# Index weights behind the input, memory turned later: the start of a two-layer encoder

## What was changed

SyncE issues the three first weight pieces right behind the input, and the memory, the norm rows and the gain behind those. The input is turned into four PSUM banks and is split straight out of them, without the scaling by ones and zeros. TensorE turns the memory and the norm rows at step `WI`, after `KI` and `QI0`, where it stood before `KI`. GpSimd issues its small loads after it has made its constants, and copies layer 0's keys to the second half of the partitions before it deals with the table. The diff, shortened:

```diff
...
                                                        stage[:, 1024:1280])
-        rows_g, rows_b = PT[0:6 * KT, 0:P], PT[0:6 * KT, P:2 * P]
+        rows_g, rows_b = stage[0:6 * KT, 1280:1280 + P], stage[0:6 * KT, 1408:1408 + P]
         TURN = [PT[:, 1024 + 512 * k:1536 + 512 * k] for k in range(4)]
...
             return ap.rearrange("p (t n) -> p t n", t=KT // 2)
+        def first_bank(k):
+            return PS[:, (6, 7, 5, 0)[k], :]
         def by_rows(ap):
...
                 sp.dma_start(N[:, b, :], x[0, b * P:(b + 1) * P, :]).then_inc(s_x, 16)
-            sp.wait_ge(rows_blank, 1)
-            for i, (gg, bb) in enumerate([(ln3_g, ln3_b), (ln1_g, ln1_b), (ln2_g, ln2_b)]):
-                r = i * 2 * KT
-                first, layers = (KT, 1) if i == 0 else (0, DEPTH)
-                for rows, src in ((rows_g, gg), (rows_b, bb)):
-                    sp.dma_start(rows[r + first:r + 2 * KT, :],
-                                 src[0:layers, :].rearrange("l (t p) -> (l t) p", p=P)).then_inc(s_rows, 16)
-            sp.dma_start(stage_gain[0:DEPTH, :], diff_norm_g).then_inc(s_rows, 16)
+            def small_rows():
+                for b in range(TB):
+                    sp.dma_start(E[:, b * D:(b + 1) * D], mem[0, b * P:(b + 1) * P, :]).then_inc(s_mem, 16)
+                sp.wait_ge(rows_blank, 1)
+                for i, (gg, bb) in enumerate([(ln3_g, ln3_b), (ln1_g, ln1_b), (ln2_g, ln2_b)]):
+                    r = i * 2 * KT
+                    first, layers = (KT, 1) if i == 0 else (0, DEPTH)
+                    for rows, src in ((rows_g, gg), (rows_b, bb)):
+                        sp.dma_start(rows[r + first:r + 2 * KT, :],
+                                     src[0:layers, :].rearrange("l (t p) -> (l t) p", p=P)).then_inc(s_rows, 16)
+                sp.dma_start(stage_gain[0:DEPTH, :], diff_norm_g).then_inc(s_rows, 16)
             def load(slot, dst, src):
...
                     g = FIRST[layer] + i
-                    if g == 2:
-                        for b in range(TB):
-                            sp.dma_start(E[:, b * D:(b + 1) * D], mem[0, b * P:(b + 1) * P, :]).then_inc(s_mem, 16)
+                    if g == SLOTS:
+                        small_rows()
                     if g >= SLOTS:
...
                             pattern=[[-1, P]], channel_multiplier=1).then_inc(iden_ready, 1)
-            pool.dma_start(table, rel_rows).then_inc(s_table, 16)
-            for i, q in enumerate((lam_q1, lam_k1, lam_q2, lam_k2)):
-                pool.dma_start(stage_lam[:, i * 128:(i + 1) * 128],
-                               q.rearrange("l d -> (l d)").partition_broadcast(P)).then_inc(s_lam, 16)
-            pool.dma_start(router[:], moe_router[0].rearrange("(t p) n -> p t n", p=P)).then_inc(s_router, 16)
             o.link(g.memset(flip8[:], 0.0))
...
             g.memset(top8[:], 0.0).then_inc(pool_done, 1)
+            pool.dma_start(table, rel_rows).then_inc(s_table, 16)
+            for i, q in enumerate((lam_q1, lam_k1, lam_q2, lam_k2)):
+                pool.dma_start(stage_lam[:, i * 128:(i + 1) * 128],
+                               q.rearrange("l d -> (l d)").partition_broadcast(P)).then_inc(s_lam, 16)
+            pool.dma_start(router[:], moe_router[0].rearrange("(t p) n -> p t n", p=P)).then_inc(s_router, 16)
+            def second_keys(layer):
+                tile_taken["v"].wait(pool, layer, TAKEN["v"].index("KI") + 1)
+                pool.dma_start(QK[D_IDX:2 * D_IDX, M_KI, :], QK[0:D_IDX, M_KI, :]).then_inc(s_keys, 16)
+            second_keys(0)
             pool.wait_ge(tail_done, 1)
...
                 pool.dma_start(HK[:, 1], far[layer]).then_inc(hankel_loaded.sem, 16)
-                tile_taken["v"].wait(pool, layer, TAKEN["v"].index("KI") + 1)
-                pool.dma_start(QK[D_IDX:2 * D_IDX, M_KI, :], QK[0:D_IDX, M_KI, :]).then_inc(s_keys, 16)
+                if layer > 0:
+                    second_keys(layer)
                 for i, (gg, bb) in enumerate(lns):
...
             pe.wait_ge(iden_ready, 1)
-            pe.wait_ge(s_rows, 16 * 7)
-            turn(PS[:, 0, 0:6 * KT], rows_g, 6 * KT)
-            turn(PS[:, 0, 64:64 + 6 * KT], rows_b, 6 * KT)
-            turn(PS[:, 0, 128:128 + DEPTH], stage_gain[0:DEPTH, :], DEPTH).then_inc(columns_ready, 1)
             pe.wait_ge(s_x, 16 * TB)
+            def turn_columns():
+                pe.wait_ge(s_rows, 16 * 7)
+                turn(PS[:, 0, 0:6 * KT], rows_g, 6 * KT)
+                turn(PS[:, 0, 64:64 + 6 * KT], rows_b, 6 * KT)
+                turn(PS[:, 0, 128:128 + DEPTH], stage_gain[0:DEPTH, :], DEPTH).then_inc(columns_ready, 1)
             def turn_memory():
...
             def turned_rows(name, layer):
-                bank = begin(name, layer)
                 k = int(name[2])
+                bank = first_bank(k) if name[:2] == "HT" and layer == 0 else begin(name, layer)
                 for b in range(TB):
...
                 elif name == "KI":
+                    project_small(g, layer)
+                elif name == "WI":
                     if layer == 0:
                         turn_memory()
-                    project_small(g, layer)
-                elif name == "WI":
+                        turn_columns()
                     head_weights(layer)
...
             split(0)
-            act.wait_ge(columns_done, 3)
             def memory():
...
                 last.then_inc(mem_hi, 1)
+                act.wait_ge(columns_done, 3)
+            def first_rows():
+                for k in range(KT // 2):
+                    tile_ready.wait(act, 0, TILE_AT[f"HT{k}"] + 1)
+                    high(turned_places(f"HT{k}")[0], first_bank(k)).then_inc(part_hi.sem, 1)
+                act.sem_inc(tile_taken["a"].sem, 2)
             def lambdas():
...
                         if name[:2] in NORM_ROW:
-                            if name[2] == "0":
+                            if name == "HT0" and layer == 0:
+                                first_rows()
+                                split(1)
+                            elif name[2] == "0" and (name[1], layer) != ("T", 0):
                                 turned(name[:2], layer)
-                                if name == "HT0" and layer == 0:
-                                    split(1)
-                                    memory()
+                        elif (name, layer) == ("WI", 0):
+                            memory()
                         elif step[2] == "a":
...
                 last.then_inc(lo_done, 1)
-            dve.wait_ge(columns_ready, 1)
-            v.tensor_copy(LG[:].rearrange("p r t -> p (r t)"), PS[:, 0, 0:6 * KT]).then_inc(columns_done, 1)
-            v.tensor_copy(LB[:].rearrange("p r t -> p (r t)"), PS[:, 0, 64:64 + 6 * KT]).then_inc(columns_done, 1)
-            for l in range(DEPTH):
-                last = v.tensor_scalar(gain[:, l:l + 1], PS[:, 0, 128 + l:129 + l], 1.0 - lam_inits[l], None, ALU.mult)
-            last.then_inc(columns_done, 1)
             split(0)
-            dve.wait_ge(columns_done, 3)
+            def columns_out():
+                dve.wait_ge(columns_ready, 1)
+                v.tensor_copy(LG[:].rearrange("p r t -> p (r t)"), PS[:, 0, 0:6 * KT]).then_inc(columns_done, 1)
+                v.tensor_copy(LB[:].rearrange("p r t -> p (r t)"), PS[:, 0, 64:64 + 6 * KT]).then_inc(columns_done, 1)
+                for l in range(DEPTH):
+                    last = v.tensor_scalar(gain[:, l:l + 1], PS[:, 0, 128 + l:129 + l], 1.0 - lam_inits[l], None, ALU.mult)
+                last.then_inc(columns_done, 1)
+                dve.wait_ge(columns_done, 3)
+            def first_rows():
+                for k in range(KT // 2):
+                    part_hi.wait(dve, 0, PARTED.index(f"HT{k}") + 1)
+                    hi, lo = turned_places(f"HT{k}")
+                    low(lo, first_bank(k), hi).then_inc(turned_lo.sem, 1)
+                dve.sem_inc(tile_taken["v"].sem, 2)
             lsum = lam_work[:, 0:2 * DEPTH].rearrange("p (i l) -> p i l", l=DEPTH)
...
             def tables():
+                columns_out()
                 dve.wait_ge(mem_hi, 1)
...
                         if name[:2] in NORM_ROW:
-                            if name[2] == "0":
+                            if name == "HT0" and layer == 0:
+                                first_rows()
+                                split(1)
+                            elif name[2] == "0" and (name[1], layer) != ("T", 0):
                                 turned(name[:2], layer)
-                                if name == "HT0" and layer == 0:
-                                    split(1)
-                                    tables()
+                        elif (name, layer) == ("WI", 0):
+                            take(name, layer)
+                            tables()
                         elif name == "QI1" and layer > 0:
```

## The computation

```python
h = x                                        # 256 x 1024, float32
for l in range(DEPTH):                       # two layers
    mix = _hybrid_mixer(h, w_in[l], ...)     # proj = h @ w_in, split into the parts of three attentions
    h = _layer_norm(ALPHA * h + mix, ln1_g[l], ln1_b[l])
    xa = _mem_cross_attention(h, mem, xattn_wq[l], xattn_wk[l], xattn_wv[l], xattn_wo[l])
    h = _layer_norm(ALPHA * h + xa, ln2_g[l], ln2_b[l])
    f = _swiglu(h, ...) if l % 2 == 0 else _moe(h, ...)   # layer 1: 8 experts, the best 2 of each row
    h = _layer_norm(ALPHA * h + f, ln3_g[l], ln3_b[l])
# one of the three attentions picks 64 keys a row by an index score:
dots = einsum('bqhd,bsd->bqhs', qi, ki) * D_IDX ** -0.5    # qi: 8 heads, ki: one key of 64
isc = einsum('bqhs,bqh->bqs', relu(dots), wi) * H_IDX ** -0.5
```

## The kernel as it stood

| | |
|---|---|
| median of three | 1768.03 us (1767.26 to 1768.85) |
| profiled execution | 1769.21 us, span 1767.5 us |
| TensorE busy | 1696.1 us (96% of the span) |
| VectorE, ScalarE busy | 1339.2 us (76%), 1035.7 us (59%) |
| TensorE busy from 0 to 10 us, from 10 to 20 us | 0.95 us, 6.17 us |
| TensorE's longest waits in the first 140 us | 9.0, 2.0 and 1.6 us, all before 18 us |
| SyncE issues the input from | 0.81 us |

### Profiler output for the unedited kernel

The page is one execution under the profiler, slowest core; times in us unless marked ns, Lnnn a source line. Parts: engine busy times, 40 slices in busy tenths (PEclk is TensorE's granted clock), DMA queues, the critical chain, the costliest instruction groups (busy, mean ns, idle before and its releaser), DMA issues.

```text
span 1767.5 us, 24708 instructions
## 1 busy us (share of the span) xinstructions
PE 1696.1 (96%) x9603; PEld 1474.4 (83%) x9603; DVE 1339.2 (76%) x1150; ACT 1035.7 (59%) x911; POOL 36.8 (2%) x73
## 2 busy tenths in 40 slices
PE   6999998999899999989999999999999999999995
PEld 6998987999799889878888888888888888888884
DVE  4866647445577566589999898898898998988984
ACT  4543444343255444367777777777777777776771
POOL 3000000000000000000000000000000000000000
PEclk9999999999999999989999999999999999999998
DMA  8443535555455344459999999999999999999982
GB/s 252 155 137 129 188 109 170 194 174 188 149 164 169 111 143 151 160 183 395 394 384 386 345 346 380 368 353 376 334 364 374 344 386 343 340 377 373 334 333 97
DMA packets 242654, 470.84 MB, mean 266 GB/s; under 512 B 9666, under 2 KB 85540, under 8 KB 242580
## 3 DMA queue, kind: packets, MB, share of 16 engines
q1 hardware_dynamic: 240244, 462.03, 73.4%
q0 software_dynamic: 2336, 7.78, 1.6%
HBM read 468.60 MB, written 1.06 MB: 266 GB/s over the span
## 4 chain that ended last, share of the span: by engine, by line
PE 92%; DVE 3%; ACT 2%; DMA 1%; issue 1%; SPq 1%; POOL 0%; DVEq 0%; ACTq 0%
PE PS L795 17%; PE PS L796 16%; PE PS L797 16%; PE PS L1263 11%; PE PS L1264 11%; PE PS L1268 11%; PE PS L791 3%; PE PS L1248 1%; PE PS L1107 1%; PE PS L1056 1%; PE PS L1306 1%; DMA R2b<-in_moe_w_dram 1%; PE PS L1095 1%; DVE SPL L1771 1%; ACT SPH L1476 0%
## 5 line engine op out<-in xcount | busy, mean ns | idle before, releaser
L1771 DVE TENSOR_TENSOR SPL<-RAW,SPH 128x2048 fp32r<-128x2048 f32 (+2 forms) x105 | 233.9, 2230 | 152.4 <-ACT SPH L1476 152.0
L1263 PE MATMUL PS<-SPH,XGH 128*128 128x512 f32 x672 | 267.2, 398 | 0.8 <-DVE SPL L1771 0.8
L1264 PE MATMUL PS<-SPL,XGH 128*128 128x512 f32 x672 | 262.2, 390 | 0.0
L1476 ACT ACTIVATE SPH<-RAW 128x2048 fp32r<-128x2048 f32 (+2 forms) x105 | 195.4, 1863 | 83.5 <-PE PS L797 74.2
L795 PE MATMUL PS<-XTH,SPH 128*128 128x256 f32 x816 | 233.5, 286 | 2.9 <-DVE XTL L1771 1.3
L796 PE MATMUL PS<-XTL,SPH 128*128 128x256 f32 x816 | 231.8, 284 | 0.0
L797 PE MATMUL PS<-XTH,SPL 128*128 128x256 f32 x816 | 231.6, 284 | 0.0
L1268 PE MATMUL PS<-SPH,XGL 128*128 128x512 f32 x672 | 180.1, 390 | 0.0
L795 PEld LDWEIGHTS PS<-XTH,SPH 128*128 128x128 f32 x816 | 157.6, 193 | 6.1 <-DVE XTL L1771 2.0
L796 PEld LDWEIGHTS PS<-XTL,SPH 128*128 128x128 f32 x816 | 157.5, 193 | 0.4
L797 PEld LDWEIGHTS PS<-XTH,SPL 128*128 128x128 f32 x816 | 157.5, 193 | 0.0
(11 more groups left out here) (292 smaller groups left out, 3541.9 us busy)
## 6 DMA issues: line engine op xcount, KB each, us to landing
R1a_flat<-in_moe_w_dram SPq DMA_DIRECT2D x56, 1024.0 KB, 7.5
R1b_flat<-in_moe_w_dram SPq DMA_DIRECT2D x56, 1024.0 KB, 7.6
R3a_flat<-in_moe_w_dram SPq DMA_DIRECT2D x56, 1024.0 KB, 7.4
R3b<-in_moe_w_dram SPq DMA_DIRECT2D x56, 1024.0 KB, 7.8
R2a<-in_moe_w_dram SPq DMA_DIRECT2D x56, 1024.0 KB, 7.8
R2b<-in_moe_w_dram SPq DMA_DIRECT2D x56, 1024.0 KB, 7.9
RAW<-in_ffn_w_dram SPq DMA_DIRECT2D x33, 1024.0 KB, 5.2
RAW<-in_w_in_dram SPq DMA_DIRECT2D x28, 1024.0 KB, 5.3
```

Of the source, the lines that this page charges most:

```text
L1263: mm(dst, XGH[:, t, s], WH[:, i, :], start=(t == 0), stop=False)
L1264: mm(dst, XGH[:, t, s], WL[:, i, :], start=False, stop=False)
L1476: return a.activation(dst, src, ACT.Copy)
L1771: return v.tensor_tensor(dst, src, hi, ALU.subtract)
```

## Measured

The edit saved 0.5% of the run time.

The changed kernel took 1760.07 us (1758.20 to 1760.27, five runs) beside 1768.03 us (1767.26 to 1769.70, five runs). The ratio is 0.995, with a 95% interval of 0.9939 to 0.9961: 0.45% faster, inside the range.

A forecast was written before the change was run, and what follows sets the result against it. TensorE was taken to be bound at the start by the memory landing last, then by its own work. Gain 9.3 - 2 - 0.4 - 1 = 5.9 us, carried to the end: 1762.0 us predicted, range 1758.5 to 1765.5.

The forecast's parts named there:

- What bounds the start: TensorE at the start: bound by what lands last, the memory; from the index projection on, by its own work.
- The sum: Gain at TensorE's start, carried to the end: 9.3 - 2 - 0.4 - 1 = 5.9 us.
- the first term: Index-key projection at the start: begins near 12 us instead of 21.30 us, some 9.3 us earlier.
- slow matmuls: Index-key projection: may run longer at the slow spacing, 0.21 us a matmul against 0.13, another 1 us lost.
- the four high parts: ScalarE before the projection: four high parts of the input at 0.63 us each, 2.5 us.
- memory and columns: Between the first two query tiles: memory's transposes hand back about 2 us, the turned columns 0.4 us.
- Why the weights came early: Index weights' load: straight behind the input usable at 8 us, against 11.43 behind seven row loads and beside GpSimd's.
- The clock: Memory's transposes at their later place: 3.67 us at most, about 2 us if the clock has risen by then.
- The strongest way to no gain: First two tiles and memory: slow spacing lasts through all 72 matmuls, some 7 us more, time 1768.5 us.
- The key copy: Before the index dots: issued near 18 us, takes 7.0 us, lands near 25 us, before the dots.

## Review

### Why the prediction was right in its range and low in its size

**The main cause, outright.** TensorE reaches the index dots at 30.40 us instead of 38.25 because two things that held its first tiles are gone together: the memory is turned after the first query tile instead of ahead of the index-key projection, and GpSimd's small loads no longer hold the DMA engines while the first weights come in. With the memory's old place put back alone in the changed kernel, TensorE waits 6.63 us for the memory, the dots start at 36.75 us and it takes 1765.46 us; with GpSimd's old order put back alone, TensorE waits 6.57 us for the first query tile's weights, the dots start at 36.69 us and it takes 1764.94 us. Either takes away 6.3 of the 7.85 us, so these losses don't add: one late load is enough to hold TensorE up. In the kernel before, GpSimd's later loads alone start the dots at 34.33 us and give 1763.33 us: 3.92 us, half of the gain at the dots, with 1.10 us of waiting still in front of them that fits the key copy (keys to the second half of the partitions). The memory's later place alone, in the kernel before, made it slower, 1778.62 us, as the dots then waited 10.41 us for the key copy.

**What bounds the start: right.** The forecast was that TensorE waits for the memory and that the projection needs only the input and the index weights. After, its longest wait is the 6.00 us for the input, and the projection starts 10.62 us earlier. What the forecast did not say is how close behind the memory the next thing to wait for stood: with the memory alone turned later in the kernel before, ScalarE had taken the last index query (`QI1`) out of PSUM only 1.18 us sooner.

**The sum: the first term was mis-sized most.** Forecast was 9.3 us for the earlier projection, less 2 for the memory, 0.4 for the norm columns and 1 for slow matmuls: 5.9 us. Measured: 20.95 - 10.33 = 10.62 us. The keys' and first query tile's matmuls took 10.45 us instead of 9.84, so 0.61 us is lost to slow spacing. From the end of that tile to `QI1` it is 2.86 us (20.78 to 23.64) instead of 0.67, so 2.19 us go to the memory, the columns and a wait of 0.48 us for ScalarE. 10.62 - 0.61 - 2.19 = 7.82 us. The step that failed is the first term, 1.3 us too small: the weights were usable at 7.10 us, not 8, and the four high parts took 2.12 us, not 2.5, so the projection began at 10.33 us and not near 12. Against that, the forecast counted from 21.30 us, where the chain's row stands, and the first matmul of the projection started at 20.95 before. The other terms were too large by 0.2 us (memory and columns, 2.4) and 0.4 us (slow matmuls, 1), so all three misses add up in the same direction.

**Why the weights came early: right for the first piece, left out for the next.** The forecast put the lateness of the index weights down to the seven row loads ahead of them and GpSimd's loads beside them. It takes both: together they keep the weights until 11.43 us, but with the row loads ahead again in the changed kernel they are usable at 7.69 us, with GpSimd's loads first again at 7.20 us, and in the kernel before with only GpSimd's loads later at 7.76 us. What GpSimd's loads hold back in the new order is the next piece, the first query tile's weights: split at 15.92 us with those loads first, at 10.17 us in the changed kernel. The forecast gave these weights no term; with GpSimd's loads first the dots start 6.29 us later.

**How GpSimd's loads do it.** With them first, 70 packets of GpSimd's queue, 0.14 MB, fill 80.4% of the 16 engines' time from 6 to 10 us. By the trace's record of each packet, 35 of them have 4096 bytes and took 1.46 us each on average; the other 35 took at most 0.05 us. Of these loads only the four of the `lam_q` and `lam_k` vectors (the lambda loads, 64 KB each) move in packets of 4096 bytes, so these are the long ones. A packet of SyncE's queue takes 0.382 x 64 us / 597 = 0.04 us. The throughput falls from 347 to 132 GB/s, and 1 MB of weights lands 5.75 us late. The Trainium skill's page "DMA: Bandwidth & Descriptors", section "Queues, rings and completion order", says that each DMA engine takes turns between the queues that have work and finishes a whole packet of one before it goes to the next. By that rule a long packet of one queue holds up the other's short ones, and the trace agrees as far as it goes: SyncE's share falls from 111.2% to 38.2% while the other queue is served; the turns of a single engine are not in the trace. The length does not belong to these loads as such: in the changed kernel the same 64 packets run from 15.4 to 18.9 us and took 0.28 us each, while the engines moved 254 GB/s from 16 to 18 us. Why they are longer at the start stays open.

**The clock: the right direction, and in part luck.** The strongest way to no gain was that the slow spacing lasts through all 72 matmuls of the first two tiles. It ended at 14.28 us, after 18 of them (0.21 us apart at 13.88 us, 0.12 us from 14.30), and the records of the granted clock begin there, at 1.00 (2.4 GHz). So the memory's transposes ran fast, 1.91 us instead of 3.67. Where the slow spacing ends is not set by the work ahead of it alone: with the same 16 transposes of the input in front, these records begin at 9.10 us in the changed kernel with the row loads ahead again, and at 10.08 us with GpSimd's loads first again, and the projection ran fast from its second or third matmul on. The 0.61 us is what this execution lost, not a fixed price.

**The key copy: right, and it hangs on the order.** It was issued at 18.39 us and took 6.3 us, so it landed near 25 us, ahead of the dots at 30.40. That holds because the change issues it ahead of the table, whose last load GpSimd issues only at 32.89 us here. In the kernel before with the memory alone turned later, it stayed behind the table: it was issued at 39.87 us, the dots waited 10.41 us for it, and the kernel took 1778.62 us.

**The smaller parts.** The input in two banks instead of four starts the dots at 31.93 us (1.53 us lost, one execution), the row loads ahead of the weights at 31.76 us (1.36 us lost).

### What to carry to other kernels

At a kernel's start, list for each queue what the first tiles wait for and in which order it lands, and count the loads of all the other queues in the same stretch too: here 0.14 MB of small ones on GpSimd's queue held a megabyte of weights back by 5.75 us. When several loads gate the start, undoing one part can show nearly the whole gain (6.3 of 7.85 us here) and doing one part only a fraction (3.92 us), so try both before a gain is credited to a part. When a step moves later, look for what another engine issues behind it in program order, as the key copy behind the table.

### What the runs showed of the hardware that was not expected

- With 0.14 MB of GpSimd's small loads in it, the stretch from 6 to 10 us moved 132 GB/s instead of 347; the lambda loads' packets of 4096 bytes took 1.46 us each there and 0.28 us when issued later. With only these loads moved, the kernel before went from 128 to 324 GB/s.
- In the kernel before with only the memory turned later, the 32 matmuls of the index dots took 5.45 us after 10.41 us of waiting; without such a wait they took 2.89 us. The granted clock stood at 0.50 (1.2 GHz) from 38.96 to 52.61 us. With GpSimd's loads first again in the changed kernel, TensorE waited 6.57 us, the granted clock stood at 0.50 from 16.91 to 23.73 us, and the matmuls behind the wait came 0.21 us apart until then. Each of these two waits at TensorE cost more than its own length.
- The column of the granted clock reads 1.00 through the first 32 us of the changed kernel, across the slow spacing of 0.21 us and the fast one of 0.12 us alike. The trace's clock records begin only at 14.28 us, where the slow spacing ends: ahead of the first record the column tells nothing, and the spacing of the matmuls has to be read instead.
